# Memory's values through eight buffers, their input read back in bf16, and x loaded during the out projection

**Trace summary.** One profiled execution on the slowest core, in us unless ns is written; L12 is line 12 of the kernel. 1 busy time (PEld: TensorE's weight loads), 2 busy tenths in 40 slices (PEclk: granted clock), 3 DMA queues, 4 the chain that ended last, 5 costly groups with the idle time before them and its releaser, 6 DMA issues.

```text
span 2361.5 us, 37295 instructions; the slowest of 8 cores (2332.0 to 2361.5 us)
## 1 busy us (share of the span) xinstructions
PE 2062.8 (87%) x14360; PEld 1374.7 (58%) x14360; DVE 932.7 (39%) x1599; ACT 657.0 (28%) x1196; POOL 112.1 (5%) x206
## 2 busy tenths in 40 slices
PE   0967895898999756999876899999999999999997
PEld 0555574666666544666542466666666666666664
DVE  3744535525455424753222233333333333333255
ACT  3446453455464412311111132200120012002221
POOL 1000000000000000000000000000000000000000
PEclk9988997999999887999987999999999999999999
DMA  9574785664433397537899735666666666666522
GB/s 227 101 141 109 159 161 103 119 119 81 77 68 63 90 190 206 78 66 130 139 157 167 138 72 103 144 121 137 130 141 130 139 125 131 134 134 125 109 74 97
DMA packets 72110, 291.40 MB, mean 123 GB/s; under 512 B 13294, under 2 KB 26734, under 8 KB 48514
## 3 DMA queue, kind: packets, MB, share of 16 engines
q0 software_dynamic: 34592, 191.56, 47.3%
q1 hardware_dynamic: 37346, 97.45, 14.6%
HBM read 449.61 MB, written 31.18 MB: 204 GB/s over the span
## 4 chain that ended last, share of the span: by engine, by line
PE 72%; DMA 14%; DVE 5%; ACT 5%; issue 3%; SPq 0%; DVEq 0%; ACTq 0%; POOLq 0%
PE ps L1033 19%; PE ps L1052 14%; PE ps L469 9%; PE ps L884 5%; PE ps L1019 5%; PE ps L1073 5%; PE ps L865 5%; DMA stg<-xT 4%; DMA o_mv<-ost 3%; PE ps L477 2%; DMA X<-xpT 2%; DMA hs<-cv 2%; DVE xc L1604 1%; DMA hs<-ck 1%; PE ps L531 1%
## 5 line engine op out<-in xcount | busy, mean ns | idle before, releaser
L1033 PE MATMUL ps<-hq,hs 128*128 128x347 bf16 (+1 forms) x3072 | 453.9, 311 | 0.0
L1033 PEld LDWEIGHTS ps<-hq,hs 128*128 128x128 bf16 x3072 | 300.3, 98 | 152.7
L469 PE MATMUL ps<-xn,hs 128*128 128x347 bf16 (+1 forms) x2256 | 357.8, 318 | 21.6 <-ACT xrb L1128 6.2
L1052 PE MATMUL ps<-hG,hs 128*128 128x347 bf16 (+1 forms) x2304 | 340.3, 311 | 0.0
L469 PEld LDWEIGHTS ps<-xn,hs 128*128 128x128 bf16 x2256 | 222.5, 100 | 140.1 <-issue 26.2
L1052 PEld LDWEIGHTS ps<-hG,hs 128*128 128x128 bf16 x2304 | 225.3, 98 | 114.6
L1512 ACT ACTIVATE hG<-tmp 128x347 bf16<-128x347 f32 (+1 forms) x192 | 94.5, 493 | 693.8 <-DVE tmp L2174 693.7
L2174 DVE SCALAR_TENSOR_TENSOR tmp<-ps,nsum 128x347 f32<-128x347 f32 (+1 forms) x192 | 99.5, 519 | 310.8 <-PE ps L1033 304.5
L2188 DVE TENSOR_TENSOR X<-X,ps 128x347 f32<-128x347 f32 x144 | 74.3, 516 | 227.8 <-PE ps L1052 227.8
L884 PE MATMUL ps<-hq,hs 128*128 128x347 bf16 (+1 forms) x768 | 118.8, 318 | 13.7 <-DMA hs<-w_cq 10.8
L477 PE MATMUL ps<-hs,xn 128*128 128x256 bf16 x1024 | 119.2, 277 | 6.6 <-ACT uc L1161 5.1
(11 more groups left out here) (376 smaller groups left out, 2121.5 us busy)
## 6 DMA issues: line engine op xcount, KB each, us to landing
hs<-w_in POOLq DMA_DIRECT2D x32, 1024.0 KB, 10.6
hs<-w_up POOLq DMA_DIRECT2D x32, 1024.0 KB, 10.6
hs<-w_down POOLq DMA_DIRECT2D x28, 1024.0 KB, 10.7
stg<-xT SPq DMA_DIRECT2D x32, 520.0 KB, 6.5
hs<-ck POOLq DMA_DIRECT2D x16, 1024.0 KB, 9.7
hs<-cv POOLq DMA_DIRECT2D x16, 1024.0 KB, 20.4
Ut<-s_C SPq DMA_DIRECT2D x32, 512.0 KB, 6.2
o_sC<-Ut SPq DMA_DIRECT2D x32, 512.0 KB, 8.4
```

The costliest lines, as they stand in the source:

```text
L469: t = e.matmul(PS[:, b, 0:n], slot[:, c, j * 128:(j + 1) * 128], xn_[:, c, t0:t0 + n], start=c == 0, stop=c == 15)
L1033: t = e.matmul(PS[:, b, 0:n], slot[:, c, j * 128:(j + 1) * 128], hq[:, c, t0:t0 + n], start=c == 0, stop=c == 15)
L1052: t = e.matmul(PS[:, b, 0:n], slot[:, c, j * 128:(j + 1) * 128], hG[:, c, t0:t0 + n], start=c == 0, stop=c == 15)
```

**Starting point.**

| what | before |
|---|---|
| time, median of 3 runs | 2356.64 us (2350.78 to 2575.85) |
| the profiled execution's time | 2363.0 us |
| its span, slowest core | 2361.5 us |
| spans of the eight cores | 2332.0 to 2361.5 us |
| TensorE matmul busy | 2062.8 us (87%) |
| VectorE busy | 932.7 us (39%) |
| ScalarE busy | 657.0 us (28%) |
| DMA moved | 291.40 MB, mean 123 GB/s |

**Reference program.**

```python
def mem_kv(mem, w):
    mn = rmsnorm(mem, w['g_mem'])                 # 256 memory tokens x 2048
    mk = (mn @ w['w_mk']).reshape(B, N_MEM, X_HEADS, X_HD)
    mv = (mn @ w['w_mv']).reshape(B, N_MEM, X_HEADS, X_HD)
    return mk, mv

def block(x, ..., w):
    y, new = mixer(rmsnorm(x, w['g_mix']), ...)   # RG-LRU and mLSTM groups, then @ w_out
    x = x + y.astype(x.dtype)
    x = x + cross_attn(rmsnorm(x, w['g_xattn']), mk, mv, w).astype(x.dtype)
    hf = rmsnorm(x, w['g_ffn'])
    x = x + (jnp.square(jax.nn.relu(hf @ w['w_up'])) @ w['w_down']).astype(x.dtype)
    return x, new
```

**Modification.** The scaled memory that memory's keys are computed from (`mnA`, `mnB`, bf16) is stored to a new tensor in memory, `mn_bf`, at the end of the first pass, and ScalarE waits for that store before it writes the gates over the buffers. At the end of the second pass `mn2` is loaded from it; until now the f32 input was loaded again and scaled on VectorE. Memory's values go out through eight buffers, one for each product, in place of two. The loads of quarters 1 to 3 of x are issued as the out projection proceeds, after its outputs 0, 2 and 5; quarter 0 is issued after the sixth store of values instead of after the fourth. The store of the mLSTM state `C32` and those of the values get semaphores of their own, and VectorE's wait for the other state stores moves from ahead of the out projection to the first sum of squares within it. The second output gate of the last block is computed outside the slot's usual order, just ahead of the sample outputs.

```diff
+    mn_d = nc.dram_tensor("mn_bf", [128, 16, 256], BF16, kind="Internal").ap()
...
-        memT2 = Plan(nc, R12 + 49920, R12 + 66560).put("memT2", [16, 256], F32)
+        p = Plan(nc, R12 + 49920, R12 + 66560)
+        ost2 += [p.put("ost2", [2, 256], F32) for _ in range(6)]
...
             def mem_values(ring, m):                                # TensorE
                 slot, hi = h_in(("mv", m))
-                e.wait_ge(DVE.sem, DVE.at("mn2"))
+                e.wait_ge(in_mem2.sem, in_mem2.at())
...
             for t in out_mem:                                       # ScalarE
                 e.wait_ge(t.sem, t.at("mk"))
+            e.wait_ge(out_mn.sem, out_mn.at())
             gate_rows(acc, 1)
...
-                    if s in (19, 22):                               # VectorE
+                    if s == 19 or s == 22 and u < 3:
                         gates_o(u, (s - 19) // 3)
...
                 if (u, s) == (3, 22):
+                    gates_o(3, 1)
                     sample_outputs()
-                    e.wait_ge(in_mem2.sem, in_mem2.at())
-                    for c8 in range(2):
-                        e.tensor_tensor(mn2[:, c8 * 8:c8 * 8 + 8, :], memT2[...], prm[...], ALU.mult)
-                    DVE.note("mn2")
...
             def mem_values(m):
                 e.wait_ge(PE.sem, PE.at("mv", m))
-                if m > 1:
-                    e.wait_ge(out_mem[m % 2].sem, out_mem[m % 2].at("mv", m - 2))
-                e.tensor_tensor(ost2[m % 2][:, :, :], ...)
+                e.tensor_tensor(ost2[m][:, :, :], ...)
...
             def add_squares(of, m):
                 if m == 0:
+                    if of == "xa":
+                        e.wait_ge(out_misc.sem, out_misc.at("end"))
+                        e.wait_ge(out_state.sem, out_state.at("end"))
...
             e.wait_ge(ACT.sem, ACT.at("rf"))                        # ahead of the out projection
-            e.wait_ge(out_misc.sem, out_misc.at("end"))
-            e.wait_ge(out_state.sem, out_state.at("end"))
...
                 if at[i] == ("out", 4):                             # GpSimd's queue
                     e.wait_ge(out_state.sem, out_state.at("end"))
-                    for t in out_mem:
-                        e.wait_ge(t.sem, t.at("end"))
+                    e.wait_ge(out_C.sem, out_C.at())
+                    e.wait_ge(out_mv.sem, out_mv.at("end"))
...
             for t in out_mem:                                       # SyncE's queue
                 t.note("mk")
+            for i in range(2):
+                e.dma_start(out=mn_d[:, i * 8:i * 8 + 8, :], in_=(mnA, mnB)[i][:, :, :]).then_inc(out_mn.sem, ...)
...
-            e.wait_ge(DVE.sem, DVE.at("ssum", 7))
-            e.wait_ge(PE.sem, PE.at("uc", 1, 3, 1, 1))
-            e.dma_start(out=memT2[:, :, :], in_=mem_d).then_inc(in_mem2.sem, ...)
+            e.wait_ge(out_mn.sem, out_mn.at())
+            e.wait_ge(DVE.sem, DVE.at("yl", 7))
+            e.dma_start(out=mn2[:, :, :], in_=mn_d).then_inc(in_mem2.sem, ...)
...
             for m in range(8):
                 e.wait_ge(DVE.sem, DVE.at("mv", m))
-                e.dma_start(out=omv_d[...], in_=ost2[m % 2][:, :, :]).then_inc(out_mem[m % 2].sem, ...)
-                if m == 3:
+                e.dma_start(out=omv_d[...], in_=ost2[m][:, :, :]).then_inc(out_mv.sem, ...)
+                if m == 5:
                     e.wait_ge(PE.sem, PE.at("xn1 end"))
                     load_X(0)
-            for t in out_mem:
-                t.note("end")
-            load_X(1)
-            for t in out_mem:
-                e.wait_ge(t.sem, t.at("end"))
-            load_X(2)
-            load_X(3)
+            out_mv.note("end")
             e.wait_ge(DVE.sem, DVE.at("Cout", 3))
-            e.dma_start(out=opC_d, in_=C32[:, :, :, :]).then_inc(out_state.sem, ...)
+            e.dma_start(out=opC_d, in_=C32[:, :, :, :]).then_inc(out_C.sem, ...)
+            e.wait_ge(out_mv.sem, out_mv.at("end"))
+            for i in range(1, 4):
+                e.wait_ge(PE.sem, PE.at("out", (0, 2, 5)[i - 1], 0, 0))
+                load_X(i)
```

More of the change, by code:

```diff
@@ L180, in build_program @@
         out_mem = [tally("out_mem%d" % i) for i in range(2)]
+        out_mv, out_mn, out_C = tally("out_mv"), tally("out_mn"), tally("out_C")
         out_mrow, out_vrow = tally("out_mrow"), tally("out_vrow")
@@ L1980, in mixer_slot @@
                 if (u, s) == (3, 22):
+                    gates_o(3, 1)
                     sample_outputs()
-                    e.wait_ge(in_mem2.sem, in_mem2.at())
-                    for c8 in range(2):
-                        e.tensor_tensor(mn2[:, c8 * 8:c8 * 8 + 8, :], memT2[:, c8 * 8:c8 * 8 + 8, :], prm[:, P_GMEM + c8 * 8:P_GMEM + c8 * 8 + 8].unsqueeze(2).to_broadcast([128, 8, 256]), ALU.mult).then_inc(DVE.sem, DVE.up())
-                    DVE.note("mn2")
                 if (u, s) in ((3, 25), (3, 27)):
@@ L1992, in mem_values @@
                 e.wait_ge(PE.sem, PE.at("mv", m))
-                if m > 1:
-                    e.wait_ge(out_mem[m % 2].sem, out_mem[m % 2].at("mv", m - 2))
-                e.tensor_tensor(ost2[m % 2][:, :, :], PS[:, acc.bank(("mv", m)), :].rearrange("p (i n) -> p i n", i=2), mcol.unsqueeze(2).to_broadcast([128, 2, 256]), ALU.mult).then_inc(DVE.sem, DVE.up("mv", m))
+                e.tensor_tensor(ost2[m][:, :, :], PS[:, acc.bank(("mv", m)), :].rearrange("p (i n) -> p i n", i=2), mcol.unsqueeze(2).to_broadcast([128, 2, 256]), ALU.mult).then_inc(DVE.sem, DVE.up("mv", m))
             for u in range(4):
@@ L2339, in sync_program @@
                 t.note("mk")
+            for i in range(2):
+                e.dma_start(out=mn_d[:, i * 8:i * 8 + 8, :], in_=(mnA, mnB)[i][:, :, :]).then_inc(out_mn.sem, out_mn.up(by=16))
+            out_mn.note()
             e.dma_start(out=osrc_d[:, :, 0:2, :], in_=src_d[:, :, 1:3, :]).then_inc(out_misc.sem, out_misc.up(by=16))
@@ L2359, in sync_program @@
                 e.dma_start(out=Mrep[:, :], in_=mrow_d[h:h + 1, :].to_broadcast([128, 1025])).then_inc(in_M.sem, in_M.up(h, by=16))
-            e.wait_ge(DVE.sem, DVE.at("ssum", 7))
-            e.wait_ge(PE.sem, PE.at("uc", 1, 3, 1, 1))
-            e.dma_start(out=memT2[:, :, :], in_=mem_d).then_inc(in_mem2.sem, in_mem2.up(by=16))
+            e.wait_ge(out_mn.sem, out_mn.at())
+            e.wait_ge(DVE.sem, DVE.at("yl", 7))
+            e.dma_start(out=mn2[:, :, :], in_=mn_d).then_inc(in_mem2.sem, in_mem2.up(by=16))
             in_mem2.note()
@@ L2367, in sync_program @@
             e.dma_start(out=opmc_d, in_=mtail[:, :, :]).then_inc(out_state.sem, out_state.up(by=16))
-            e.dma_start(out=opm_d, in_=gcar[:, 2:3]).then_inc(out_state.sem, out_state.up(by=16))
+            e.dma_start(out=opm_d, in_=gcar[:, 2:3]).then_inc(out_state.sem, out_state.up("end", by=16))
             def load_X(i):
@@ L2374, in sync_program @@
                 e.wait_ge(DVE.sem, DVE.at("mv", m))
-                e.dma_start(out=omv_d[:, m * 256:(m + 1) * 256].rearrange("(i p) n -> p i n", p=128), in_=ost2[m % 2][:, :, :]).then_inc(out_mem[m % 2].sem, out_mem[m % 2].up("mv", m, by=16))
-                if m == 3:
+                e.dma_start(out=omv_d[:, m * 256:(m + 1) * 256].rearrange("(i p) n -> p i n", p=128), in_=ost2[m][:, :, :]).then_inc(out_mv.sem, out_mv.up(by=16))
+                if m == 5:
                     e.wait_ge(PE.sem, PE.at("xn1 end"))
                     load_X(0)
-            for t in out_mem:
-                t.note("end")
-            load_X(1)
-            for t in out_mem:
-                e.wait_ge(t.sem, t.at("end"))
-            load_X(2)
-            load_X(3)
-            e.wait_ge(DVE.sem, DVE.at("Cout", 3))
-            e.dma_start(out=opC_d, in_=C32[:, :, :, :]).then_inc(out_state.sem, out_state.up("end", by=16))
+            out_mv.note("end")
+            e.wait_ge(DVE.sem, DVE.at("Cout", 3))
+            e.dma_start(out=opC_d, in_=C32[:, :, :, :]).then_inc(out_C.sem, out_C.up(by=16))
+            out_C.note()
+            e.wait_ge(out_mv.sem, out_mv.at("end"))
+            for i in range(1, 4):
+                e.wait_ge(PE.sem, PE.at("out", (0, 2, 5)[i - 1], 0, 0))
+                load_X(i)
             e.wait_ge(DVE.sem, DVE.at("vrow", 1))
@@ L2412, in sync_program @@
                     e.dma_start(out=y_d[:, m - 3:m + 1, t0:t0 + n], in_=X[:, m - 3:m + 1, t0:t0 + n]).then_inc(out_y.sem, out_y.up(by=16))
-            for t in out_U + out_mem + [out_y, out_misc, out_state]:
+            for t in out_U + out_mem + [out_mv, out_y, out_misc, out_state, out_C]:
                 e.wait_ge(t.sem, t.n)
```

**Outcome.** New time over old: 0.9856, so faster.

| | before | after |
|---|---|---|
| time, median | 2356.35 us | 2320.72 us |
| time, lowest to highest | 2350.78 to 2575.85 us | 2317.76 to 2322.78 us |
| ratio to before, 95% interval | | 0.9856 [0.9833, 0.9878] |
| the profiled execution's time | 2363.0 us | 2322.78 us |
| its span, slowest core | 2361.5 us | 2321.1 us |

The kernel is faster by 35.6 us, 1.4%: less than 2%, and clear of the measurement's uncertainty. The highest time of before is of a disturbed execution; such executions are left out of every ratio and of the median times under the experiments.

What follows compares the result with a forecast made beforehand. With the store and memory waits gone, weight loads were to limit the values products, and the projection to run at full speed. 49 us gained less 8 at the boundary gives 2357 - 41 = 2316 us, range 2298 to 2334.

Steps and rivals of the forecast that it cites:

- The start of the values products: End of second pass: half the bytes come earlier for memory, so the first values product starts near 804 instead of 818.
- Weights as the next limit: Values products: only four weight blocks are held, so the last four are asked for from about 808; one load takes 11.2 us.
- the last value near 844: Values products: the four last weight loads overlap, and the last is estimated to land near 844.
- the projection at 861: Out projection: starts near 861, after a tail of about 13 us from the last value.
- The x loads cost nothing: Out projection: each quarter of x is asked for three or more rows of output ahead, so the loads cost nothing.
- 861 + 7.2 + 108.4: Out projection: starts near 861, takes 7.2 + 108.4 us and ends near 978, some 49 us earlier.
- The boundary costs 8 us: Pass boundary: the gates also wait for the new 1 MB bf16 store, behind a 256 KB store; charged 8 us.
- All the waits in the chain go: Before the out projection: value stores (18.29, 20.21, 23.05 us), state store (17.74) and the 14.6 us memory wait all go.
- The sum: Whole kernel: 49 us gained at the projection's end less 8 at the boundary, 41 us; 2357 - 41 = 2316 us.

**Why the prediction was right, and where it was not.**

The forecast was 2316 us, from 2298 to 2334, most likely faster by less than 2%. The time is 2320.72 us, 35.6 us less than before. Most of the waits that were to go are gone. One term that the forecast put at nothing was not nothing, and the limit that it named for the values hardly bound; that the total came so close is in part luck.

**The main cause.** TensorE's work at the end of the second pass no longer stands behind stores, and its input for memory's values is ready sooner. By stages, medians of the eight cores of one profiled execution each; "the gates" are ScalarE's first instruction of the second pass's gates:

| stage | before | after |
|---|---|---|
| ScalarE's wait before the gates | 11.5 us | 18.2 us |
| from the gates to the first values product | 416.2 us | 403.1 us |
| from there to VectorE's first addition to x in the out projection (the stretch) | 100.2 us | 75.5 us |
| from there to its last such addition | 107.8 us | 107.6 us |

The second row is the input read back in bf16: with the old f32 load in the full change it was 415.9 us again, and the kernel took 2331.1 us, 10 more. The third row is the larger part, 24.7 us, and three things share it. With the state store's wait taken from ahead of the out projection, and nothing else, the stretch fell to 89.2 us and the kernel took 2344.6 us: 11.0 us. With the full change but two buffers it was 79.9 us: 9.3 more. The bf16 input did not shorten the stretch (73.9 us without it), so these 9.3 us are most likely the later loads of x's quarters 1 to 3; no run has that edit by itself, nor the moved output gate. The eight buffers are the last 4.4 us. So they are not the main cause: without them the kernel took 2326.7 us, and put alone into the kernel before they gave nothing (2355.3 us, ratio 1.0004), since VectorE then waited 42.2 to 46.9 us for the mLSTM state's store where it had waited 15.6 to 19.5.

The rows add up to 31 us; the other 4 or 5 of the 35.6 are not assigned. The profiles can't assign them, as the start of the first values product lies 5 to 10 us earlier than in the profile of before in the two kernels too whose edits act only behind it.

**The start of the values products: right, with luck on the profiled core.** Forecast near 804 us in place of 818; it is 803.02 on the profiled core, and the wait of 14.6 us for the scaled memory is gone. But the cost of the boundary lies ahead of it and belongs in it too. The profiled core had come to the wait before the gates at 382.1 us, where it was 390.0 in the profile of before, in a part of the program that the change leaves alone. Counted from the gates the first product comes 11.8 us sooner on this core, and 13.1 by the median.

**Weights as the next limit, the last value near 844, the projection at 861: right in time, hardly in kind.** The last values product starts at 842.01 us and the out projection at 859.31. The last load of values' weights is issued at 819.35 us and takes 22.2 us, so it lands at 841.6, just ahead of its use. The estimate rested on loads that overlap, and they did: the last four took 15.0, 17.1, 20.7 and 22.2 us to landing, where 11.2 was the median of all eight before. But TensorE hardly waited for them: 1.2 to 2.6 us on six of the cores, with nothing charged to them on the other two. The longest of these waits:

```profile
PE ps L544 <- DMA hs<-w_mv: 2.6, 1, 2.6
```

From 800 to 840 us TensorE was busy for 35.94 us of 40. What set the length was mostly its own work, and the weights came just in time for it.

**The x loads cost nothing: this step failed.** The forecast looked at how far ahead each quarter is asked for within the projection, which is true of quarters 1 to 3. Quarter 0 is needed by the first output, and it is issued behind six stores of values, most of them still under way now that nobody waits for them. It took 43.3 us to land in place of 16.8 in the kernel before (41.5 to 44.7 in place of 14.0 to 28.4 on the eight cores), and TensorE waited 13.3 us for it with the projection begun. So the projection ended at 988.5 us and not at 978 (the terms of the forecast, 861 + 7.2 + 108.4, give 976.6). With the quarter issued ahead of the stores it took 13.6 us (11.1 to 15.2), the wait was gone on every core, and the kernel took 2309.6 us. The Trainium skill, page "DMA: Bandwidth & Descriptors", section "Queues, rings and completion order", says that on each DMA engine the descriptors of a queue are consumed in ring order; the two landing times, 43.3 us behind the stores and 13.6 us ahead of them, agree with that. They are not a pure measure of it: the load ahead of the stores was also issued 28 us earlier, beside fewer weights. And with the eight buffers alone, where it stands behind four stores, it took 45.3 to 51.6 us, so the number of stores ahead of it is not all that counts.

**The boundary costs 8 us: right in kind, somewhat too high.** ScalarE's wait before the gates is 15.6 to 21.2 us on the eight cores where it was 10.7 to 12.6, 6.7 more by the medians. With the bf16 input stored some 17 us sooner the wait was 10.7 to 12.4 us again, but the kernel took 2317.6 us, only 3 us less, which the intervals do not separate from none.

**All the waits in the chain go: too simple.** The forecast listed the value stores (18.29, 20.21 and 23.05 us) and the state store (17.74 us) as waits that go together. They went, but their times do not add up to a gain. With two buffers put back into the full change, VectorE waited 27.5 to 44.3 us for the value stores again and the kernel lost only some 6 us (2326.7). When the values come sooner, the stores pile up on one queue, and what stands behind them pays: the state store where the buffers are added alone, x in the full change. The forecast's arithmetic escaped this because it did not add the waits, but rebuilt the stretch from the loads that limit it.

**The sum.** Forecast: 49 us from the projection's end, less 8. The projection's end moved by 38.7 us on the profiled core (1027.2 to 988.5), with the cost of the boundary already in it, where 41 were expected. That closeness is luck: some 8 of the 38.7 us are the earlier arrival at the gates, which is no effect of the change, and they stand against the missed wait of 13.3 us for x. The forecast had 14 + 35 - 8 us for the start, the stretch and the boundary; the stages show 13 + 25 - 7, and the missing 10 us of the stretch are about what x's wait costs.

**What to carry to other kernels.**

When buffers are added so that stores no longer hold back an engine, look at what is issued behind those stores on the same queue: the wait moves to the first transfer whose data is needed soon. Issue that one first, even if the stores are ready; here this was worth about 10 us, for no bytes.

A wait in the chain is worth what is left when it is gone. Rebuild the stretch from the next limit instead of adding up the waits: some 27 to 44 us of waits for stores were worth about 6 us, or nothing, by what stood behind them.

**What the runs showed of the hardware.**

- With many stores outstanding on SyncE's queue, a store of 256 KB takes up to 45.8 us to land (8.2 us for one issued beside x's first quarter in the kernel before, median 19.3 there, 36.2 after the change), with the DMA engines at 1.02 of a full share. The issue itself then blocks: a value store's issue took 375 ns at the median and up to 10,722 ns in the kernel after, where it took 372 and at most 388 ns before. In the kernel after, the queue's timeline shows two value stores and then the state store (start us, us, what):

```profile
842.26 15.00 SPq L2378 DMA_DIRECT2D o_mv<-ost  x2
857.35 10.38 SPq L2384 DMA_DIRECT2D o_pC<-C  x1
```

- Weight loads on GpSimd's queue slowed down too at that time: in the kernel after, the four loads of 1 MB issued from 828.59 to 846.21 us landed in 20.4 to 25.6 us, while x's quarter, twice their size on the chip, took 43.3 us on SyncE's. In the kernel before such loads took 12.4 to 15.1 us. So the long landing is not one of SyncE's queue alone.
- TensorE's granted clock follows its idle time, and not at once. In the wait for x TensorE had stopped by 868 us and worked again from 879.84. Stretches of 2 us after (stretch, length, busy and instructions of each engine, granted clock, DMA share, GB/s):

```profile
868.00:870.00 2.00, 0.00 (x0) 0.00 (x0) 0.00 (x0) 0.00 (x0) 0.00 (x0) 1.00 0.80 182
...
872.00:874.00 2.00, 0.00 (x0) 0.00 (x0) 0.00 (x0) 0.00 (x0) 0.00 (x0) 0.50 1.03 433
...
882.00:884.00 2.00, 2.00 (x9) 1.04 (x7) 1.62 (x4) 0.81 (x1) 0.00 (x0) 0.50 0.71 150
...
886.00:888.00 2.00, 2.00 (x16) 1.33 (x14) 0.88 (x2) 0.00 (x0) 0.00 (x0) 1.00 1.13 383
```

  A share of 1.00 is the upper level, 2.4 GHz, and 0.50 the lower, 1.2 GHz: at the lower TensorE got through 9 matmuls in 2 us, at the upper through 16. In the kernel before the mean was 0.67 from 880 to 920 us, with TensorE busy for 15.29 of the 40.
